# Page scores of the sample tokens with queries stationary in column quarters, turned back with identity columns

## The chip, the cores and the metric

One NeuronCore of a Trainium2 chip runs the kernel. The metric is the device time of one execution in microseconds. Its engines are TensorE (PE in the profile; its weight loads are PEld), VectorE (DVE), ScalarE (ACT), GpSimd (POOL) and SyncE (SP), which here issues most of the DMAs. Each works its own queue in order; semaphores tie them together.

## The reference, cut to what matters

A decoder step with two layers: a gated MLP mixer, then stick-breaking attention, each with a SwiGLU FFN, for 1024 prompt tokens and 8 x 4 sample tokens. The change is in the attention of the sample tokens (8 samples, 4 tokens each, 16 heads of 64, 256 past keys in two pages of 128):

```python
def stick_breaking(q, k, v, bias, q_pos, k_pos):
    z = jnp.einsum('bthd,bshd->bhts', q, k).astype(jnp.float32) * (HEAD_DIM ** -0.5) \
        + bias.astype(jnp.float32)[None, :, None, None]
    causal = k_pos[None, :] < q_pos[:, None]
    log_beta = jax.nn.log_sigmoid(z)
    log_rest = jnp.where(causal, jax.nn.log_sigmoid(-z), 0.0)
    after = lax.cumsum(log_rest, axis=3, reverse=True) - log_rest
    a = jnp.where(causal, jnp.exp(log_beta + after), 0.0)
    out = jnp.einsum('bhts,bshd->bthd', a, v.astype(jnp.float32))
    return out.astype(q.dtype)
...
            k_past = cache_k[page_table].reshape(DB, past, N_HEADS, HEAD_DIM)
            v_past = cache_v[page_table].reshape(DB, past, N_HEADS, HEAD_DIM)
            k_all = jnp.concatenate([k_past, k_s], axis=1)
...
        ys = stick_breaking(q_s, k_all, v_all, b_sb_bias[j], qpos_s, kpos_s).reshape(DB, L, D_MODEL) @ b_w_o[j]
```

## The kernel before, in words

Attention works on eight pairs of heads (`pair(p, c)` for pairs 0 to 6, `last_pair` for 7), written out by hand as one list of calls per engine. A pair holds the prompt's attention in twelve steps s (0 to 11): `scores` (PE), `biased` (ScalarE), `capped` (VectorE), `exp_part` and `log_part` (ScalarE), `softplus`, `softplus_high` and `softplus_low` (VectorE), `take_later` and `carry` (PE), `logits` (VectorE), `weights` (ScalarE), `a_low` (VectorE), `values` (PE). Between them PE computes the next pair's k, q and v in nine chunks c0 to c8 (`x_turn(("c", n))`, L1536, 24 matmuls each), and turns blocks by matmuls with the identity: finished k and v chunks (k0 to k2, v0 to v2, L1489) and the sample tokens' key pages (p0 to p3, four pages each, L1553). In the last pair nine u units of the output projection (L1547) take the chunks' place after v0. All chunks and turnings use one PSUM bank, `aux[:, 0]`, one after the other: each waits until the one before it in `X_ORDER` has been copied out, by ScalarE for p, k and v (`turned`, L2145 to L2165) and by VectorE for c (`chunk_evicted`, L3012).

The sample tokens of a pair use the other bank, `aux[:, 1]`, whose first 192 columns are `zs`: three blocks of 64, for page 0, page 1 and the new tokens; 64 is 8 samples x 2 heads x 4 tokens. `sample_start` seeds them with the bias (L1563) and a mask (L1566). A page set p0 to p3, turned and copied into `k_page_t[:, rnd % 2]`, holds both pages of two samples. `sample_scores(p, c, rnd)` adds to `zs`: for each page one matmul with the 128x128 block of turned keys as weights and the sample's 8 columns of `q_blk` moving (L1500). Round 3 adds the scores against the new tokens' own keys `k_s` (L1504). VectorE's `sample_capped` (L3075), ScalarE's `sample_log` (L2210, L2212), VectorE's `sample_softplus` (L3079), PE's `sample_later` (L1571 to L1576), ScalarE's `sample_weights` (L2216), PE's `sample_values` (L1588), ScalarE's `sample_rows` (L2220, into `s_row`), PE's `sample_turned` (L1597) and VectorE's `sample_out` (L3045) follow. `sample_values` puts 32 weight columns into each column quarter of PE and streams 128 columns through it; its result lies in columns 256 to 511 of the same bank.

float32 matmuls with float32 operands appear as two records each in the trace. Semaphores that matter: `s_scored` (one per round), `aux_out` (copies out of the shared bank), `s_out`, `s_turned`. `SC` is 64, `DL` 4, `DB` 8, `PAGES` 2, `PG` 4, `P` 128.

## Time and profile before

| What | us |
|---|---|
| median of three runs | 2614.57 |
| lowest and highest of them | 2613.02, 2615.01 |
| the profiled execution's own time | 2614.33 |
| its span in the trace | 2612.5 |
| PE busy in the span | 2525.5 |
| VectorE busy | 1698.9 |
| ScalarE busy | 1000.5 |

Attention's pairs lie between 1110 and 1795 us of the span; the rest is the mixer, the two FFNs and the norms. A record's start and duration are in us; matmuls overlap in the pipeline, so that their durations sum to more than the time they take, and the difference of two starts is the better price. The chain view cuts the overlap away: its pieces follow each other. Idle time in brackets names who released the engine; "issue" is time in which the engine waited for nothing that the trace shows, such as the issue of a DMA by that engine.

### The profile page before, as it was taken

The numbers are of one execution on the slowest core, as the hardware profiler recorded it, in microseconds if no ns is written. First come the engines' busy times: TensorE is split into PE (matmuls) and PEld (weight loads), VectorE is DVE, ScalarE is ACT, GpSimd is POOL, SyncE is SP. The second block draws the span as 40 slices with busy tenths as digits, with TensorE's granted clock in tenths as the row PEclk, the third lists the DMA queues.
The fourth block names the chain that finished last, engine by engine and source line by source line (L and its number), as shares of the span: only waits on it lengthen the run. The fifth ranks groups of instructions, "written<-read, shape, count | busy, mean of one in ns | idle before, by whom it ended". The sixth has DMA issues, their size and how long they took to land.

```text
span 2612.5 us, 44346 instructions
## 1 busy us (share of the span) xinstructions
PE 2525.5 (97%) x17835; PEld 2411.5 (92%) x17835; DVE 1698.9 (65%) x1937; ACT 1000.5 (38%) x1480; POOL 978.7 (37%) x616
## 2 busy tenths in 40 slices
PE   8999989999999999999999999999989999999997
PEld 7989988999999999988888888879889999999997
DVE  4244497556666766778788878885785545567565
ACT  4222153222221111377777777774432222221113
POOL 4643435878985876000000000000245555552110
PEclk9999999999999999999999999999999999999999
DMA  4111223544445664422222231244222222234211
GB/s 132 42 42 34 74 76 96 174 151 158 152 146 216 221 219 152 152 86 84 82 74 80 89 99 61 88 129 160 82 82 82 66 88 77 82 139 162 94 66 75
DMA packets 271134, 284.93 MB, mean 109 GB/s; under 512 B 14810, under 2 KB 213778, under 8 KB 270930
## 3 DMA queue, kind: packets, MB, share of 16 engines
q1 hardware_dynamic: 252770, 272.79, 31.8%
q10 hardware_dynamic: 18160, 9.31, 1.2%
q8 instruction: 141, 2.31, 0.4%
q14 instruction: 63, 0.52, 0.1%
HBM read 195.37 MB, written 86.67 MB: 108 GB/s over the span
## 4 chain that ended last, share of the span: by engine, by line
PE 73%; DVE 10%; issue 3%; ACT 2%; POOL 1%; DMA 1%; ACTq 0%; SPq 0%; DVEq 0%; POOLq 0%
PE ps L1318 24%; PE ps L1407 16%; PE aux L1536 8%; PE aux L1318 4%; PE ps L1146 4%; PE ps L1453 3%; PE ps L1481 3%; PE ps L1435 2%; PE ps L1801 2%; PE ps L1465 2%; DVE s_lo L2833 1%; PE aux L1500 1%; PE aux L1547 1%; DVE h L2924 1%; DVE sp_part_odd L2984 1%
## 5 line engine op out<-in xcount | busy, mean ns | idle before, releaser
L1318 PE MATMUL ps<-s_hi,ring 128*128 128x264 f32 x2016 | 382.0, 287 | 19.1 <-DVE h L2770 8.0
L1065 POOL TENSOR_TENSOR ring<-w_raw,ring 128x512 fp32r<-128x512 f32 x44 | 79.2, 1799 | 844.4 <-ACT ring L1969 844.4
L1318 PEld LDWEIGHTS ps<-s_hi,ring 128*128 128x128 f32 x2016 | 320.4, 191 | 21.7 <-DVE h L2770 8.4
L1407 PE MATMUL ps<-s_hi 128*128 128x352 f32 x1008 | 326.8, 324 | 11.2 <-DVE h L2932 4.5
L1407 PE MATMUL ps<-s_hi,s_lo 128*128 128x352 f32 x1008 | 325.1, 323 | 0.0
L1407 PE MATMUL ps<-s_lo,s_hi 128*128 128x352 f32 x1008 | 323.7, 321 | 0.0
L1318 PE MATMUL ps<-s_lo,ring 128*128 128x264 f32 x1008 | 288.9, 287 | 0.0
L2932 DVE TENSOR_TENSOR h<-h,ps 128x1056 f32<-128x1056 f32 x144 | 180.3, 1253 | 144.2 <-PE ps L1407 142.9
L1065 POOL TENSOR_TENSOR ring<-ring_plain,ring 128x512 fp32r<-128x512 f32 x90 | 132.6, 1491 | 270.4 <-DVE w_hi_plain L2613 228.4
L1969 ACT CAST ring<-ring_plain 128x512 fp32r<-128x512 f32 x90 | 52.0, 621 | 435.4 <-DVE ring_plain L2606 432.7
L1407 PEld LDWEIGHTS ps<-s_hi 128*128 128x128 f32 x1008 | 189.0, 187 | 16.0 <-DVE h L2932 7.9
L1318 PEld LDWEIGHTS ps<-s_lo,ring 128*128 128x128 f32 x1008 | 193.4, 192 | 0.0
L1146 PE MATMUL ps<-near_hi,w_hi 128*128 128x352 f32 x576 | 187.3, 325 | 4.7 <-DVE near_lo L2423 4.7
L1407 PEld LDWEIGHTS ps<-s_hi,s_lo 128*128 128x128 f32 x1008 | 190.4, 189 | 0.0
L1407 PEld LDWEIGHTS ps<-s_lo,s_hi 128*128 128x128 f32 x1008 | 189.6, 188 | 0.0
L2003 ACT CAST s_hi<-a_plain 128x2112 fp32r<-128x2112 f32 x22 | 43.3, 1967 | 381.0 <-PE ps L1407 335.2
L1146 PE MATMUL ps<-near_hi,w_lo 128*128 128x352 f32 x576 | 187.3, 325 | 0.0
L1146 PE MATMUL ps<-near_lo,w_hi 128*128 128x352 f32 x576 | 187.2, 325 | 0.0
L1536 PE MATMUL aux<-in_hi,w_hi 128*128 128x384 f32 (+1 forms) x528 | 172.7, 327 | 1.5 <-issue 0.7
L1536 PE MATMUL aux<-in_lo,w_hi 128*128 128x384 f32 (+1 forms) x528 | 170.3, 322 | 0.0
L1536 PE MATMUL aux<-in_hi,w_lo 128*128 128x384 f32 (+1 forms) x528 | 169.8, 322 | 0.0
L1318 PE MATMUL ps<-a_hi,ring 128*128 128x264 f32 x736 | 142.4, 286 | 4.0 <-DVE h L2770 3.5
(386 smaller groups left out, 6843.9 us busy)
## 6 DMA issues: line engine op xcount, KB each, us to landing
hid_kept<-h SPq DMA_DIRECT2D x44, 528.0 KB, 6.1
a_plain<-hid_kept SPq DMA_DIRECT2D x44, 528.0 KB, 5.5
w_raw<-in_w_gate_dram SPq DMA_DIRECT2D x44, 512.0 KB, 4.9
w_hi<-kept_hi SPq DMA_DIRECT2D x30, 512.0 KB, 4.0
w_lo<-kept_lo SPq DMA_DIRECT2D x30, 512.0 KB, 5.3
h_kept<-h SPq DMA_DIRECT2D x24, 528.0 KB, 3.4
h<-h_kept SPq DMA_DIRECT2D x24, 528.0 KB, 6.4
w_raw<-in_w_down_dram SPq DMA_DIRECT2D x24, 512.0 KB, 4.4
```

The costliest lines, as they stand in the source:

```text
L1065: gp.tensor_tensor(lo, src, as32(hi), ALU.subtract).then_inc(part_ready, 1)
L1146: last = mm(out[:, c, 0:CH], w[:, ks], x[:, k, c * CH:c * CH + CH], start=(k == 0 and n == 0), stop=(k == KT - 1 and n == 2))
L1318: last = mm(pairs[bank][:, c, 0:QC], w[:, ks], x[:, k, c * QC:c * QC + QC], start=(fresh and k == 0 and n == 0), stop=(k == HK - 1 and n = ...
L1407: last = mm(out[:, c, 0:CH], w[:, ns], x[:, c * CH:c * CH + CH], start=(f == 0 and m == 0), stop=(f == 1 and m == 2))
L1435: last = mm(ps[:, e, c0:TB], kq[rows, c, kn, P * j:P * j + P], kq[rows, c, qn, TB * b + c0:TB * b + TB], start=(m == 0), stop=(m == 2 and ...
L1453: last = mm(ps[:, 2 + e, c0:TB], neg_tri_r[:], sp_parts[s % 2][:, x, e, c0:TB], start=(first and x == 0), stop=(x == 1), skip_group_check= ...
L1465: last = mm(ps[:, 2 + e, c0:TB], neg_rest_r[:], sp_parts[s % 2][:, x, e, c0:TB], start=False, stop=(x == 1), skip_group_check=True)
L1481: last = mm(ps[:, 4 + e, c0:TB], v_part[:, j, 2 * e:2 * e + 2, :].rearrange("p n d -> p (n d)"), a_part[:, x, e, c0:TB], start=(first and ...
L1536: last = mm(xb[:, 0:CW[chunk]], w[:, ks], x[:, k, cols], start=(k == 0 and m == 0), stop=(k == KT - 1 and m == 2), skip_group_check=True)
L1801: last = mm(out[:, c, 0:CH], w[:, ks], x[:, k, c * CH:c * CH + CH], start=(k == first_k and m == 0), stop=(k == KT - 1 and m == 2))
L1969: nc.scalar.copy(hi, src).then_inc(part_hi, 1)
L2932: vec.tensor_tensor(chunks(h[:, n, :]), chunks(h[:, n, :]), out, ALU.add).then_inc(tile_out, 1)
```

## The change

The page scores are computed the other way round. A round's four matmuls now take `q_blk` as weights, the 8 columns of up to four samples (32, 24, 16 or 8 columns), each in a column quarter of its own, and stream the 128 keys of a turned page; their result `z_turned` has a row for each of those queries and a column for each key. Of the queries loaded beside a page only those of the page's own sample are used later. Round rnd writes columns 256 + 128 x (rnd % 2) onward of the bank. After rounds 1 and 3 ScalarE copies two rounds' results to SBUF (`z_rows_out`), into `s_row` and into a part of `k_page_t[:, 0]` called `z_late`; round 2 waits for the first copy, since it writes to the same place. `sample_summed` then seeds `zs` as before, and for each round uses the copied rows as weights with 32 columns of the identity moving, which picks the wanted queries and turns them back, adding them to `zs`; the matmul with `k_s` follows, and a new semaphore `s_summed` is raised. What waited for `s_scored` to use or free `zs`, `q_blk` and `k_page_t` across pairs now waits for `s_summed`. `sample_start` goes from between p1 and carry(0) (last pair: after v1) to inside `sample_summed`. In `pair` VectorE's `sample_capped` moves from behind softplus(6) to behind logits(6). In `last_pair` round 2 moves behind values(3).

```diff
+        z_late = k_page_t[:, 0, 0:2, :]
...
-            sync.wait_ge(s_scored, 4 * PAIRS)
+            sync.wait_ge(s_summed, PAIRS)
...
             def sample_scores(p, c, rnd):
 
                 pe.wait_ge(aux_out, aux_at(p, ("p", rnd), not isinstance(p, int) or p < PAIRS - 1) + 1)
+                if rnd == 0:
+                    pe.wait_ge(q_blk_done, 3 * p + 3)
+                elif rnd == 2:
+                    pe.wait_ge(z_rows_in, 2 * p + 1)
                 for i in range(PG):
-                    b, j = divmod(PG * rnd + i, PAGES)
-                    at = j * SC + b * 2 * DL
-                    last = mm(zs[:, at:at + 2 * DL], k_page_t[:, rnd % 2, i, :], q_blk[:, b, :],
-                              start=False, stop=False, skip_group_check=True)
-                if rnd == 3:
-                    pe.wait_ge(k_s_done, p + 1)
-                    last = mm(zs[0:RS, 2 * SC:3 * SC], k_s[:, c, :], q_blk[:].rearrange("p b l -> p (b l)"),
-                              start=False, stop=False, skip_group_check=True)
+                    b = (PG * rnd + i) // PAGES
+                    wide = min(4, DB - b)
+                    last = mm(z_turned[32 * i:32 * i + 2 * DL * wide, rnd % 2, :],
+                              q_blk[:, b:b + wide, :].rearrange("p b l -> p (b l)"),
+                              k_page_t[:, rnd % 2, i, :], start=True, stop=True, skip_group_check=True)
                 last.then_inc(s_scored, 1)
 
+            def sample_summed(p, c):
+
+                pe.wait_ge(z_rows_in, 2 * p + 2)
+                sample_start(p, c)
+                picked = ident[:].rearrange("p (m j x) -> p j m x", m=2, j=PAGES)[:, :, :, 0:2 * DL]
+                z_at = zs[:, 0:2 * SC].rearrange("p (j m l) -> p j m l", j=PAGES, l=2 * DL)
+                for rnd in range(4):
+                    rows = s_row if rnd < 2 else z_late
+                    mm(z_at[:, :, 2 * rnd:2 * rnd + 2, :], rows[:, rnd % 2, :], picked,
+                       start=False, stop=False, skip_group_check=True)
+                pe.wait_ge(k_s_done, p + 1)
+                mm(zs[0:RS, 2 * SC:3 * SC], k_s[:, c, :], q_blk[:].rearrange("p b l -> p (b l)"),
+                   start=False, stop=False, skip_group_check=True).then_inc(s_summed, 1)
+
...
+                    if r == 0 and (not isinstance(p, int) or p > 0):
+                        act.wait_ge(s_summed, p)
...
+            def z_rows_out(p, part):
+                act.wait_ge(s_scored, 4 * p + 2 * part + 2)
+                if part == 0 and p > 0:
+                    act.wait_ge(s_turned, p)
+                nc.scalar.copy(s_row[:] if part == 0 else z_late,
+                               aux[:, 1, 2 * P:4 * P].rearrange("p (h k) -> p h k", h=2)).then_inc(z_rows_in, 1)
...
                 exp_part(p, c, 4)
+                z_rows_out(p, 0)
                 log_part(p, c, 4)
...
             def q_block(p):
                 if not isinstance(p, int) or p > 0:
-                    dve.wait_ge(s_scored, 4 * p)
+                    dve.wait_ge(s_summed, p)
...
             def sample_capped(p):
-                dve.wait_ge(s_scored, 4 * p + 4)
+                dve.wait_ge(s_summed, p + 1)
```

In `last_pair` ScalarE has `z_rows_out(p, 0)` behind the copy of p3 and `z_rows_out(p, 1)` behind log(5), and PE has `sample_summed` behind v0.

The first place that counts is on PE, pair 1, from the turning of p1 to the v1 turning. L1553 turns pages, L1563 and L1566 are the seed, L1465 is carry(0), L1489 the v1 turning. Before:

```order
L1553 MATMUL aux<-ident,k_page 128x128 [waits kp_in1,chunk_out]
L1553 MATMUL aux<-ident,k_page 128x128 x3
L1563 MATMUL aux<-s_bias,neg_ones 128x192 [waits s_out,q_blk_done]
L1566 MATMUL aux<-s_mask,ident 32x64
L1465 MATMUL ps<-sp_part,neg_rest_r 128x128 [waits t_done]
L1465 MATMUL ps<-sp_part,neg_rest_r 128x128 x3
L1489 MATMUL aux<-ident,staged 128x128 [waits chunk_out,aux_out]
L1489 MATMUL aux<-ident,staged 128x128 x2
```

Now (the lines have moved: L1572 turns pages, L1469 is the carry, L1493 the v1 turning):

```order
L1572 MATMUL aux<-ident,k_page 128x128 [waits kp_in1,chunk_out]
L1572 MATMUL aux<-ident,k_page 128x128 x3
L1469 MATMUL ps<-sp_part,neg_rest_r 128x128 [waits t_done]
L1469 MATMUL ps<-sp_part,neg_rest_r 128x128 x3
L1493 MATMUL aux<-ident,staged 128x128 [waits chunk_out,aux_out]
L1493 MATMUL aux<-ident,staged 128x128 x2
```

The two seed matmuls are gone from between p1 and the v1 turning, which waits for p1's copy (`aux_out`).

The second place is on PE in pair 1 behind chunk c5 (its last matmul is the first row), up to take_later(6). Before, with L1435 and L1440 for scores(8):

```order
L1536 MATMUL aux<-in_hi,w_lo 128x288
L1435 MATMUL ps<-kq 128x128 [waits zb_done]
L1435 MATMUL ps<-kq 128x128 x5
L1440 MATMUL ps<-mask_b,ident_b 128x128 x2
L1453 MATMUL ps<-sp_part,neg_tri_r 128x512 [waits sp_split]
```

Now, with L1439 and L1444 for scores(8):

```order
L1555 MATMUL aux<-in_hi,w_lo 128x288
L1582 MATMUL aux<-s_bias,neg_ones 128x192 [waits s_out,q_blk_done,z_rows_in]
L1585 MATMUL aux<-s_mask,ident 32x64
L1521 MATMUL aux<-ident,s_row 128x2x16 x2
L1521 MATMUL aux<-ident,k_page_t 128x2x16 x2
L1524 MATMUL aux<-q_blk,k_s 32x64 [waits k_s_done]
L1439 MATMUL ps<-kq 128x128 [waits zb_done]
L1439 MATMUL ps<-kq 128x128 x5
L1444 MATMUL ps<-mask_b,ident_b 128x128 x2
L1457 MATMUL ps<-sp_part,neg_tri_r 128x512 [waits sp_split]
```

The seed, four identity matmuls (L1521) and the `k_s` matmul (L1524) stand ahead of scores(8), and the first of them waits for `z_rows_in`.

The third place is ScalarE in pair 1 from weights(5) on (L2127 and L2128; now L2146 and L2147) over k_high(1) and exp(7) to biased(8). Before:

```order
L2127 ACTIVATE a_part<-zb 128x1024 [waits pv_done,t_done]
L2128 ACTIVATE zb<-zb 128x1024
L2155 CAST kq<-staged 128x384 [waits z_done,chunk_out]
L2134 ACTIVATE sp<-sp 128x1024 [waits m_done]
L2140 ACTIVATE sp<-sp 128x1024 [waits e_done]
L2117 ACTIVATE zb<-ps,pair_bias 128x128 [waits a_split,z_done]
```

Now:

```order
L2146 ACTIVATE a_part<-zb 128x1024 [waits pv_done,t_done]
L2147 ACTIVATE zb<-zb 128x1024
L2174 CAST kq<-staged 128x384 [waits z_done,chunk_out]
L2153 ACTIVATE sp<-sp 128x1024 [waits m_done]
L2233 COPY k_page_t<-aux 128x256 [waits s_scored]
L2159 ACTIVATE sp<-sp 128x1024 [waits e_done]
L2136 ACTIVATE zb<-ps,pair_bias 128x128 [waits a_split,z_done]
```

L2233 is `z_rows_out(p, 1)`, writing `z_late`, a part of `k_page_t`; it stands between exp(7) and log(7), and `sample_summed` on PE waits for it.

## Rows read from the trace of the kernel before

**Rows 1.** Page, part 1: busy us (share of the span) xinstructions.
```profile
PE 2525.5 (97%) x17835; PEld 2411.5 (92%) x17835; DVE 1698.9 (65%) x1937; ACT 1000.5 (38%) x1480; POOL 978.7 (37%) x616
```

**Rows 2.** Windows, one pair: us, then each engine's busy us (instructions), granted clock, DMA.
```profile
1279.00:1363.50 84.50, 83.37 (x572) 72.29 (x572) 68.08 (x105) 62.00 (x101) 0.00 (x0) 1.00 0.26 82
```

**Rows 3.** Chain that ended last, pair 0: start us, us, what.
```profile
1182.01 0.27 PE aux L1571 x2
1182.28 0.17 PE aux L1573 x2
```

**Rows 4.** The same chain in pair 2.
```profile
1292.14 0.52 PE aux L1563 x2
1292.66 0.22 PE aux L1566 x2
...
1293.47 0.35 PE aux L1489 x3
...
1322.04 0.79 PE aux L1500 x8
...
1326.95 0.23 PE aux L1504 x2
...
1332.40 0.48 PE ps L1435 x6
...
1335.43 0.37 ACT k_row L2147
...
1357.31 1.45 PE aux L1588 x48
```

**Rows 5.** Timeline of PE: start us, us, engine, line, what [idle before <-releaser].
```profile
1358.35 0.40 PE L1588 MATMUL aux<-v_row,s_wide 128*32 128x128 f32 x8
1358.69 0.97 PE L1453 MATMUL ps<-sp_part,neg_tri_r 128*128 128x384 f32 x4
```

**Rows 6.** Timelines around ScalarE's copies of turned keys, pair 2.
```profile
1282.91 0.44 PE L1489 MATMUL aux<-ident,staged 128*128 128x128 f32 x2 [0.62 <-ACT k_page_t L2165]
...
1292.23 0.59 ACT L2165 COPY k_page_t<-aux 128x512 f32<-128x512 f32 x1 [0.42 <-PE aux L1553]
```

**Rows 7.** Timelines of ScalarE (pair 2) and PE (pair 3) at the third turning.
```profile
1303.85 1.06 ACT L2140 ACTIVATE sp<-sp 128x1024 f32<-128x1024 f32 x1 [1.40 <-issue]
1304.82 0.57 ACT L2165 COPY k_page_t<-aux 128x512 f32<-128x512 f32 x1
...
1390.01 0.44 PE L1536 MATMUL aux<-in_hi,w_hi 128*128 128x384 f32 x1 [0.20 <-ACT k_page_t L2165]
```

**Rows 8.** Timeline of ScalarE, pair 2, before scores(8); last row the copy of s_row.
```profile
1326.88 1.25 ACT L2117 ACTIVATE zb<-ps,pair_bias 128x512 f32<-128x512 f32 x2
1328.40 1.06 ACT L2127 ACTIVATE a_part<-zb 128x1024 fp32r<-128x1024 f32 x1 [0.27 <-PE ps L1481]
...
1330.72 1.06 ACT L2134 ACTIVATE sp<-sp 128x1024 f32<-128x1024 f32 x1
1331.81 1.06 ACT L2140 ACTIVATE sp<-sp 128x1024 f32<-128x1024 f32 x1
...
1358.82 0.38 ACT L2220 COPY s_row<-aux 128x256 f32<-128x256 f32 x1
```

**Rows 9.** Last pair: chain, timelines of PE and VectorE, then windows as in rows 2.
```profile
1740.56 1.58 PE ps L1435 x5
1742.14 0.84 PE aux L1489 x3
...
1735.54 1.19 PE L1481 MATMUL ps<-a_part,v_part 128*128 128x512 f32 x4 [2.04 <-DVE a_part L2989]
...
1740.60 0.36 DVE L3075 TENSOR_SCALAR s_wide<-aux 128x192 f32<-128x192 f32 x1 [1.64 <-PE aux L1504]
...
1745.64 0.36 DVE L3079 TENSOR_TENSOR s_wide<-aux,s_wide 128x192 f32<-128x192 f32 x1 [1.26 <-ACT s_wide L2212]
...
1736.70:1740.10 3.40, 3.40 (x13) 3.02 (x12) 2.26 (x2) 3.40 (x5) 0.00 (x0) 0.51 0.61 214
```

More of the change, by code:

```diff
@@ L566, in yoco_step @@
         s_scored = sem("s_scored")
+        z_rows_in = sem("z_rows_in")
+        s_summed = sem("s_summed")
         s_e = sem("s_e")
@@ L1422, in _ @@
             o_turned = aux[:, 1, 0:2 * P].rearrange("p (h r) -> p h r", h=2)
+            z_turned = aux[:, 1, 2 * P:4 * P].rearrange("p (h k) -> p h k", h=2)
             def scores(p, c, s):
@@ L1619, in pair @@
                 x_turn(p, c, ("p", 1), True)
-                sample_start(p, c)
                 carry(p, c, 0)
@@ L1655, in pair @@
                 x_turn(p, c, ("c", 5), True)
+                sample_summed(p, c)
                 scores(p, c, 8)
@@ L1695, in last_pair @@
                 x_turn(p, c, ("v", 1), False)
-                sample_start(p, c)
                 scores(p, c, 3)
@@ L1714, in last_pair @@
                 sample_scores(p, c, 1)
-                sample_scores(p, c, 2)
                 carry(p, c, 3)
@@ L1718, in last_pair @@
                 values(p, c, 3)
+                sample_scores(p, c, 2)
                 take_later(p, c, 4)
@@ L1722, in last_pair @@
                 x_turn(p, c, ("v", 0), False)
+                sample_summed(p, c)
                 carry(p, c, 4)
@@ L2282, in pair @@
                 exp_part(p, c, 7)
+                z_rows_out(p, 1)
                 log_part(p, c, 7)
@@ L2348, in last_pair @@
                 turned(p, c, ("p", 3), False)
+                z_rows_out(p, 0)
                 biased(p, c, 6)
@@ L2352, in last_pair @@
                 log_part(p, c, 5)
+                z_rows_out(p, 1)
                 turned(p, c, ("v", 0), False)
@@ L3142, in pair @@
                 softplus(p, c, 6)
-                sample_capped(p)
                 softplus_high(p, c, 6)
@@ L3149, in pair @@
                 logits(p, c, 6)
+                sample_capped(p)
                 softplus(p, c, 7)
```

## The prediction

> **What bounds the kernel now.** I read the busy table first: PE is busy 2525.5 of 2612.5 us and nothing else passes two thirds [rows 1]. That says where time lies, not what an edit in attention is worth, so the next view is the window of one head pair: 84.5 us long, PE busy 83.37 of it, VectorE 68.08, ScalarE 62.00, clock 1.00 [rows 2]. PE has about 1 us of air per pair. But PE busy is the sum of many pieces that wait in order for ScalarE copies and for VectorE, so the third view is the chain of waits through one pair with the timelines beside it [rows 4, 6 to 8]. The question for each saving is: how far behind PE does the next releaser stand?
>
> Pairs 1 to 6 repeat; I work on pair 2, and s is a step (0 to 11).
>
> **What the diff removes and adds on PE.** Four rounds of page scores (L1500, four matmuls each, two records per matmul) lie on the chain with 0.79 us each [rows 4]. In their place come four rounds with 32 columns of stationary operand and 128 streamed. The nearest row is the sample values (L1588), of just that shape: 48 records in 1.45 us, that is 1.45/6 = 0.24 us for eight [rows 4]; the last eight start at 1358.35 and the next full-width matmul starts at 1358.69, 0.34 us later [rows 5]. A round that stands alone pays entry and exit, so I take 0.35 us (0.24 to 0.35): each round gives back 0.79 - 0.35 = 0.44 us, four give 1.76.
>
> The Trainium skill (TensorEngine Tiling (Array Packing), Overview and Key Properties) offers up to a fourfold gain where the small dimension is 32 or less, and says that changing the tiling mode drains the engine. By the fourfold gain a round would be 0.20 us; by the 0.34 us of the last eight it is not, and the second rule is the one the row bears out. The difference would be 0.6 us of PE work per pair.
>
> The seed (`sample_start`, L1563 and L1566) costs 0.52 + 0.22 = 0.74 us [rows 4]; it is not removed but moved, from between p1 and carry(0) to just ahead of scores(8). The small matmul with `k_s` (0.23 us, [rows 4]) moves to the same place. New are four matmuls with identity columns: 128x128 weights, 32 moving columns. The bounds are 0.17 us (128x128 weights, 64 columns) and 0.27 us (128 columns) [rows 3]; the page matmuls at 0.79/4 = 0.20 us have the same weights and 8 columns, and I take that. So `sample_summed` is 0.74 + 4 x 0.20 + 0.23 = 1.77 us in one piece, 1.87 with a restart after a wait: v1's kind of turning is 0.35 us for three matmuls in the flow [rows 4], but 0.44 for two after a wait [rows 6].
>
> By PE's own work a pair gains 1.76 + 0.74 + 0.23 - 1.77 = 0.96 us. Now where each piece goes.
>
> **Seed out of the way before v1: -0.40 us.** carry(0) and the v1 turning come 0.74 us earlier, from 1293.47 to 1292.73 [rows 4]. The v1 turning shares its bank with p1, whose copy ends at 1292.23 + 0.59 = 1292.82 [rows 6]; that copy waited for p1 itself and cannot come earlier. So PE starts at about 1292.88, 0.59 earlier, and pays some 0.19 for the restart: -0.40 (range -0.59 to -0.30). Pair 0 has the same copy late relative to PE; there I count nothing.
>
> **Rounds 0 and 1: nothing.** Both stand between the v0 turning and chunk c3. c3 needs the bank that p2's copy frees. ScalarE's line there is: v_row copy as soon as v0 is turned, two DMA issues (it idles 1.40 us for them), the log of step 3 at 1303.85, then the k_page_t copy at 1304.82 to 1305.39 [rows 7]. None of it waits for rounds 0 or 1. In pair 3 PE already waits 0.20 us for this copy [rows 7]. PE would be 0.88 us early and waits 0.9 to 1.1 us instead: 0 on the path.
>
> **Rounds 2 and 3 and the k_s matmul: -0.55 us.** From the end of values(3) at 1322.04 PE saves 2 x 0.44 + 0.23 = 1.11 us up to the end of c5 (before: 1332.40, [rows 4]), so c5 would end at 1331.29. But `sample_summed` first waits for `z_rows_out(p, 1)`, which ScalarE has behind weights(5), k_high and exp(7). That line started at 1328.40 after 0.27 us idle for values(4) [rows 8]; with values(4) earlier it moves by these 0.27 and no more, since the activation ahead (1326.88 to 1328.13) is pinned. The copy stands where the log stood, 1331.81 - 0.27 = 1331.54 (0.1 earlier at best, since it needs nothing of exp(7)), and has the size of the s_row copy, 0.38 us [rows 8]: PE sees it at about 1331.85. It stands ready at 1331.29 and waits 0.56. Of 1.11 us 0.55 are left (0.45 to 0.75).
>
> **sample_summed ahead of scores(8): +1.87 us** (1.7 to 2.3). All in front of scores(8), take_later(6), values(5) and the k2 turning. ScalarE's k_row copy at 1335.43 [rows 4] waits for that turning, and behind it the chain runs over weights(6), VectorE's a_low(6) and the split of step 7 back to PE: nothing in it starts by anything else, so the delay passes whole.
>
> **The rest costs nothing.** `z_rows_out(p, 0)`, 0.38 us of ScalarE after exp(4), is covered by the idle before its next k_row copy; if that cover were gone it would cost 0.38 us a pair. VectorE's cap of the sample scores moves behind logits(6), in front of a_low(6), where VectorE waits for ScalarE anyway (cover gone: 0.3 us). ScalarE's p0 copy, VectorE's `q_block` and SyncE's loads of h now wait for `s_summed`, all long after it; behind SyncE's wait stand only loads that the output projection needs.
>
> **Sum for a pair.** -0.40 + 0 - 0.55 + 1.87 = +0.92 us, six times = +5.5. Pair 0: -0.55 + 1.87 = +1.3.
>
> **Last pair.** Round 2 now comes after values(3), round 3 is shorter, but the sum of the scores comes after scores(7) and the v0 turning. VectorE's `sample_capped` (L3075) already waits 1.64 us for PE there [rows 9], with logits(4) and step 5 queued behind it. PE's new load ahead of it: scores(7) 1.58, v0 0.84 (both at the half clock, [rows 9]), round 2 0.5, `sample_summed` without the k_s matmul about 1.9 with part at half clock; minus about 1.0 on round 3 and 0.4 from the seed: +3.4 us. VectorE idles 1.26 us for the log in the same row of work [rows 9], which absorbs that much: +2.1 (1 to 4).
>
> **Total:** 5.5 + 1.3 + 2.1 = +8.9 us. The profiled execution has a span of 2612.5 and a time of 2614.33; the median is 2614.57. So span 2621.4, median 2623.5. With the low ends per pair (-0.59 - 0.75 + 1.7 = +0.36) it is 6 x 0.36 + 0.9 + 1 = +4; with the high ones (-0.30 - 0.45 + 2.3 = +1.55) it is 9.3 + 1.9 + 4 = +15.
>
> **Rivals.** (a) *PE's work decides.* If the copies came early enough, each pair would gain 0.96 us: 8 x 0.96 = 7.7, time 2606.9. For it: PE 83.37 busy of 84.5. Against it: PE already waits for exactly the copy behind rounds 0 and 1; it decides only if p2's copy ended by 1304.4 instead of 1305.39 and the second ScalarE copy by 1331.3 instead of 1331.85. That the quarters don't stream at once is no rival of weight: 48 records of L1588 fit into 1.45 us [rows 4]. Chance 0.08.
> (b) *About even.* The waits are smaller than worked out, or ScalarE's DMA issues are shorter when they meet less traffic (part of rounds 0 and 1 comes through): about -0.9 to +0.3 per pair, time 2610 to 2618. The point where it turns is one: rounds 0 and 1 through by 0.9 us. Chance 0.20.
> (c) *The forecast*, +4 to +15: chance 0.60.
> (d) *The clock.* In the last pair a wait of 2.04 us is followed by a stretch with the granted clock at 0.51 [rows 9]: 1.2 instead of 2.4 GHz. Chunk c3 would now have a wait of about 1 us in each pair. If that lowered the clock, each pair would run 3.4 us or more of PE work at half speed, +1.7 to +3.4: with the forecast +21 to +33, time 2636 to 2647. Against it: the wait of 0.62 before v2 [rows 6] lowers nothing. Chance 0.10; 0.02 is left for others.
>
> **How the numbers follow.** The likeliest case gives 2623.5. Leaving out (a) and most of (d) and taking in most of (b), the range is 2612 to 2631. A measurement here tells apart 0.2%, 5.2 us. Faster by more: (a), 0.08. Within: most of (b) and the low edge of (c), 0.27. Slower: 0.65.
>
> **What would show it.** Right: in the profile after, PE waits near 1 us before chunk c3 for k_page_t; a PE wait of 0.4 to 0.7 us before the seed for a ScalarE copy; identity matmuls near 0.2 us; a pair of 85.4 us. Wrong: no wait at c3 and a pair of 83.6 us (a); granted clock under 1.00 in pairs 1 to 6 (d). The weakest numbers are the restart after c5 and the last pair.

## The result and the profile after

The changed kernel takes 2627.37 us (median of 6, 2626.37 to 2629.76) against 2614.3 of the kernel before on the same chip (6 runs, 2613.02 to 2615.6): ratio 1.0051, 95% interval 1.004 to 1.0062. It is 13 us slower. Its profiled execution has a span of 2626.1 us (before 2612.5).

The page, part 1, of the changed kernel (columns as in [rows 1]):

```profile
PE 2529.1 (96%) x17899; PEld 2399.3 (91%) x17899; DVE 1702.1 (65%) x1937; ACT 1002.8 (38%) x1496; POOL 978.6 (37%) x616
```

PE's busy time rises by 3.6 us and the span by 13.6, so that 10 us of the loss are idle time of PE. The windows of pairs 2 and 3 (start to start of the first page turning; columns as in [rows 2], the last three being granted clock, DMA share, GB/s):

```profile
1285.42:1370.73 85.31, 83.07 (x580) 70.03 (x579) 67.89 (x105) 62.13 (x103) 0.00 (x0) 1.00 0.26 82
1370.73:1457.36 86.63, 84.64 (x579) 71.20 (x578) 67.90 (x105) 62.13 (x103) 0.00 (x0) 0.98 0.26 81
```

The same distance in the kernel before is 84.47 and 84.33 us. All pairs, from the first page turning of one to that of the next, in us (sum: from pair 0's to the last pair's):

| pair | 0 | 1 | 2 | 3 | 4 | 5 | 6 | sum |
|---|---|---|---|---|---|---|---|---|
| before | 81.04 | 84.25 | 84.47 | 84.33 | 84.08 | 84.27 | 85.23 | 587.67 |
| changed | 83.65 | 85.03 | 85.31 | 86.63 | 85.03 | 84.98 | 85.76 | 596.39 |

+8.72 us lie in these seven pairs and +2.64 in the last one (its first turning to the output projection: 92.34 and 94.98 us). Another 2.02 us were there before attention began (1116.74 against 1114.72), in code that is the same; over all kernels of this study that start varies from 1114.43 to 1118.13, so I count it as no part of the change. Up to there the changed kernel's execution has five stretches of 3.4 us at the lower clock and that of the kernel before four; one more costs up to 1.7 us. 8.72 + 2.64 + 2.02 = 13.38 of the 13.6.

The chain that ended last, pair 2 of the changed kernel (start us, us, what); the lines answer to [rows 4] and [rows 7]. L1493 is the v1 turning, L1508 a round of page scores, L1555 a chunk, L1582 and L1585 the seed, L1521 the identity matmuls, L1524 the `k_s` matmul, L2233 `z_rows_out`:

```profile
1287.80 0.48 ACT k_page_t L2186
...
1297.64 0.60 ACT k_page_t L2186
...
1298.28 0.55 PE aux L1493 x3
...
1309.96 0.58 ACT k_page_t L2186
...
1336.53 0.27 ACT k_page_t L2233
...
1336.84 0.59 PE aux L1582 x2
...
1338.89 0.48 PE ps L1439 x6
```

Three times the chain goes over ScalarE's copies of turned keys: ahead of the v2 turning, of the v1 turning and of chunk c3. In the kernel before it does so twice, and not ahead of v1:

```profile
1282.38 0.48 ACT k_page_t L2165
...
1304.82 0.58 ACT k_page_t L2165
```

Ahead of the seed it now comes from `z_rows_out` (the row 1336.53; `z_late` is a part of `k_page_t`). The seed starts at 1336.84 and scores(8) at 1338.89: `sample_summed` takes 2.05 us of PE. What PE waits for in attention (1110 to 1810 us: total, times, longest), first in the changed kernel:

```profile
PE aux L1493 <- ACT k_page_t L2186: 6.4, 13, 0.7
PE aux L1555 <- ACT k_page_t L2186: 4.9, 8, 0.9
...
PE aux L1582 <- ACT k_page_t L2233: 2.3, 8, 0.9
...
PE ps L1457 <- DVE sp_part_odd L3016: 1.3, 8, 0.2
```

and in the kernel before:

```profile
PE aux L1489 <- ACT k_page_t L2165: 3.7, 6, 0.6
PE ps L1453 <- DVE sp_part_odd L2984: 2.4, 9, 0.4
...
PE aux L1536 <- ACT k_page_t L2165: 0.6, 3, 0.3
```

Three waits have grown or are new: ahead of the v1 turning (6 became 13 waits: the v1 turnings joined the v2 turnings), ahead of chunk c3 (L1555) and ahead of the seed (L1582). The timeline of PE in pair 2 shows the last two with what surrounds them (idle time before in brackets):

```profile
1306.88 0.42 PE L1508 MATMUL aux<-k_page_t,q_blk 128*32 128x128 f32 x8
1307.23 0.97 PE L1457 MATMUL ps<-sp_part,neg_tri_r 128*128 128x384 f32 x4
...
1310.58 0.44 PE L1555 MATMUL aux<-in_hi,w_hi 128*128 128x384 f32 x1 [0.91 <-ACT k_page_t L2186]
...
1336.84 0.59 PE L1582 MATMUL aux<-s_bias,neg_ones 1*128 1x192 f32 x2 [0.20 <-ACT k_page_t L2233]
...
1337.59 0.63 PE L1521 MATMUL aux<-ident,s_row 128*128 128x32 f32 x4
1338.05 0.61 PE L1521 MATMUL aux<-ident,k_page_t 128*128 128x32 f32 x4
1338.59 0.30 PE L1524 MATMUL aux<-q_blk,k_s 128*32 128x64 f32 x2
```

From start to start a round takes 0.35 us, the four identity matmuls 1.00.

Pairs 0 and 3 have grown more than the rest (2.61 and 2.30 us against 0.53 to 0.95) for another reason, which the granted clock shows. Windows of pair 3 and pair 0 (columns as above), then the timeline of PE in pair 3:

```profile
1424.24:1427.65 3.41, 3.41 (x15) 2.71 (x12) 0.91 (x1) 0.63 (x2) 0.00 (x0) 0.50 0.47 190
1168.24:1171.65 3.41, 3.41 (x12) 2.33 (x12) 2.62 (x4) 0.36 (x2) 0.00 (x0) 0.50 0.16 65
```

```profile
1423.69 0.30 PE L1524 MATMUL aux<-q_blk,k_s 128*32 128x64 f32 x2
...
1424.65 2.06 PE L1457 MATMUL ps<-sp_part,neg_tri_r 128*128 128x512 f32 x4
```

A quarter of a microsecond behind `sample_summed` (it ends at 1423.99) PE's clock fell to half, 1.2 GHz, for a stretch of 3.4 us; take_later took 2.06 us there and 1.18 in pair 2. Pair 3 is 1.6 us longer than pair 4. In the kernel before no pair from 0 to 6 has such a stretch.

### The profile page after: what moved, and what is told of

Its sections match the earlier page's. It is cut to its first block, busy times and chain, and to the rows that moved or that the text cites. A ratio compares the mean times of both kernels' runs of the same rounds, so it can differ in the third digit from the quotient of the medians.

```text
span 2626.1 us, 44514 instructions
## 1 busy us (share of the span) xinstructions
PE 2529.1 (96%) x17899; PEld 2399.3 (91%) x17899; DVE 1702.1 (65%) x1937; ACT 1002.8 (38%) x1496; POOL 978.6 (37%) x616
## 4 chain that ended last, share of the span: by engine, by line
PE 69%; DVE 9%; ACT 5%; issue 4%; DMA 1%; POOL 1%; ACTq 1%; SPq 0%; DVEq 0%; POOLq 0%
PE ps L1321 25%; PE ps L1410 16%; PE aux L1555 7%; PE aux L1321 4%; PE ps L1149 4%; PE ps L1457 2%; PE ps L1485 2%; PE ps L1820 2%; PE ps L1439 2%; PE ps L1469 1%; PE aux L1566 1%; ACT zb L2147 1%; ACT a_part L2146 1%; DVE h L2956 1%; DVE s_lo L2865 1%
## 5 line engine op out<-in xcount | busy, mean ns | idle before, releaser
L1555 PE MATMUL aux<-in_hi,w_hi 128*128 128x384 f32 (+1 forms) x528 | 172.8, 327 | 5.5 <-ACT k_page_t L2186 4.9
L1555 PE MATMUL aux<-in_lo,w_hi 128*128 128x384 f32 (+1 forms) x528 | 170.3, 323 | 0.0
L1555 PE MATMUL aux<-in_hi,w_lo 128*128 128x384 f32 (+1 forms) x528 | 169.8, 322 | 0.0
```

Of the source, the lines that this page charges most:

```text
L1555: last = mm(xb[:, 0:CW[chunk]], w[:, ks], x[:, k, cols], start=(k == 0 and m == 0), stop=(k == KT - 1 and m == 2), skip_group_check=True)
```

## The experiments

All were timed against the kernel before on the same chip; ratios are to it, with their 95% interval. Names in b_ are edits of the kernel before, in a_ of the changed one.

### Is the cheap round worth anything, and where?

`b_r01` takes most of rounds 0 and 1 out of the kernel before, `b_r23` the same of rounds 2 and 3 (the latter shown; three quarters of these rounds' page scores are left out):

```diff
-                for i in range(PG):
+                for i in range(PG if rnd < 2 else 1):
```

> The kernel before with one matmul instead of four in rounds 0 and 1 of the page scores (three quarters of those scores are left out): 6 x 0.20 = 1.2 us of PE work less per pair. Theory (PE waits for ScalarE's copy of p2 before chunk c3): 0 to -2 us in all, and a wait of about 1.2 us before c3 in every pair. Rival (PE's work decides): 8 x 1.2 = -9.6 us and no such wait.

> The kernel before with one matmul instead of four in rounds 2 and 3 (three quarters of those scores are left out), again 1.2 us of PE work less per pair. Theory (nothing late between p3 and scores(8)): most of it arrives, -6 to -9 us in all. Rival (ScalarE's steps 4 to 7 are as late as its copy of p2): 0 to -2 us.

`b_r01`: 2615.07 us, ratio 1.000 (0.999 to 1.001), the seven pairs sum to 587.67 as before. `b_r23`: 2606.64 us, 0.9967 (0.9955 to 0.9979), sum 580.33, pairs 2 to 5 from 82.94 to 83.12. The same saving (a round goes from 0.79 us to 0.14, 1.3 for two) is worth nothing in rounds 0 and 1, and in rounds 2 and 3 the sum falls by 7.3, 1.05 a pair; pairs 2 to 5 alone fall by 1.25 on average. The timelines of PE and ScalarE of `b_r01` say why:

```profile
1304.00 0.72 PE L1481 MATMUL ps<-a_part,v_part 128*128 128x256 f32 x4
1306.26 0.44 PE L1536 MATMUL aux<-in_hi,w_hi 128*128 128x384 f32 x1 [1.54 <-ACT k_page_t L2165]
```

```profile
1303.61 1.01 ACTq L2186 DMA_DIRECT2D out_dram<-v_row  x1
1304.67 1.06 ACT L2140 ACTIVATE sp<-sp 128x1024 f32<-128x1024 f32 x1 [1.50 <-issue]
1305.63 0.57 ACT L2165 COPY k_page_t<-aux 128x512 f32<-128x512 f32 x1
```

PE arrives 1.5 us early at c3 and waits for a copy that stands behind two DMA issues and a log on ScalarE. So the copy that PE waits for in [rows 7] was the limit already.

### Which ScalarE instruction holds PE up?

`a_log3` puts the copy of p2 ahead of the log of step 3; `a_rows1` puts the second `z_rows_out` ahead of weights(5):

```diff
-                log_part(p, c, 3)
                 turned(p, c, ("p", 2), True)
+                log_part(p, c, 3)
```

```diff
+                z_rows_out(p, 1)
                 weights(p, c, 5)
                 k_high(p, c, 1)
                 exp_part(p, c, 7)
-                z_rows_out(p, 1)
```

> The changed kernel, in pairs 0 to 6 ScalarE copies p2 ahead of log(3) instead of behind it. The copy ends about 0.95 us earlier. Theory (this copy swallowed rounds 0 and 1): the wait before c3 goes and each pair is 0.8 to 1.0 us shorter, -5.5 to -7 us against the changed kernel, ratio to before about 1.0025. Rival (the next wait takes it, since log(3) and with it VectorE's step 3 come 0.6 us later): 0 to -2 us against the changed kernel.

> The changed kernel, in pairs 0 to 6 ScalarE's second copy of score rows stands ahead of weights(5) instead of behind exp(7), some 3 us earlier. Theory (PE waits for it, and the low clock in pairs 0 and 3 comes with this wait): no wait before the seed, clock 1.00 in pairs 0 to 6, 0.3 to 0.6 us less per pair plus 1 to 3 us of half clock, -3 to -6 us against the changed kernel. Rival (weights(5) pushed 0.3 us later costs as much as the wait): within 1 us of the changed kernel, and the low clock may stay.

`a_log3`: 2628.5 us, 1.0049 (1.0036 to 1.0063). Its two undisturbed pairs of full length are 84.37 and 84.33 us, some 0.7 less than in the changed kernel, near the theory's 0.8 to 1.0. Pairs 2, 4, 5 and 6 are 85.83 to 87.28 long and the sum rises to 598.71: each of the four has a stretch at the lower clock that begins 52.5 to 55.5 us into the pair, behind `sample_summed` (a fifth stands at the start of pair 0). Pair 2's in the windows view:

```profile
1335.81:1339.22 3.41, 3.41 (x14) 2.69 (x11) 1.11 (x1) 0.63 (x2) 0.00 (x0) 0.50 0.46 187
```

The clock is not all of it: in pair 5 one DMA issue of ScalarE took 2.44 us and PE waited 1.42 at c3, and in pair 2 PE waited 1.01 for VectorE's `sp_part_odd`. So the copy was the limit at c3, and lifting it alone brought nothing in the total of this kernel: the stretches and these two waits outweighed it. That the edit itself makes more stretches is not shown; their number differs between executions of the same code (below). `a_rows1`: 2627.85 us, 1.0055 (1.0042 to 1.0069). The wait at the seed is gone. Pairs 1 to 3 are 85.06, 84.57 and 84.75 long, on average 0.3 less than the undisturbed pairs of the changed kernel (85.09) and 0.1 to 0.8 more than in the kernel before. Pair 5 is 86.59, since one DMA issue of ScalarE took 2.60 us there and PE waited 2.47 at c3. The theory that the low clock comes with the wait is out: pair 4 (86.25) has a stretch right behind the block, with no wait ahead of it. The total is within 1 us of the changed kernel, as the rival had it: the second `z_rows_out` is no lever.

### Where should the new PE work stand?

`a_seed` brings the seed forward, ahead of round 1 in pairs 0 to 6, where PE has the wait for p2's copy coming. In this kernel the seed doesn't reach the scores, since the later rounds open groups of their own in its bank, so the bias and mask of the sample scores are left out of the result. `a_late` leaves the seed in `sample_summed` but puts that behind scores(9), so that the k2 turning and scores(8) go first; VectorE's cap moves behind `softplus_high(7)`:

```diff
                 x_turn(p, c, ("c", 5), True)
-                sample_summed(p, c)
...
                 scores(p, c, 9)
+                sample_summed(p, c)
                 carry(p, c, 6)
```

> The changed kernel, in pairs 0 to 6 the seed (0.74 us) stands ahead of round 1 instead of in front of the identity matmuls. Theory (everything ahead of scores(8) passes whole, everything ahead of c3 is swallowed by PE's wait of 0.7 to 0.9 us there): 0.74 us less per pair, 85.0 to 84.3 in undisturbed pairs, -5 us in all and more if stretches of half clock go with the seed. Rival (the time ahead of scores(8) is not what counts, since ScalarE's step 7 is late there anyway): less than 0.2 us per pair.

> The changed kernel, in pairs 0 to 6 sample_summed stands behind scores(9) instead of ahead of scores(8), so that the k2 turning no longer waits for it; VectorE's cap of the sample scores stands behind softplus_high(7). Theory (PE's wait of 0.15 to 0.4 us for step 7 is all the air behind k2, the rest of the 2.0 us is paid there as PE work): 0.2 to 0.5 us less per pair, -1.5 to -3.5 us. Rival (the whole delay of the chain was the price): 1.5 us less per pair, -10 us. If low clock comes from the block of small matmuls behind a wait, it becomes rarer here.

`a_seed`: 2623.04 us, 1.0027 (1.0017 to 1.0037), sum 588.8, pairs 1 to 5 from 84.25 to 84.53; PE's wait at c3 falls from 4.9 us in total to 0.4. Of the 7.6 us that its seven pairs are shorter than those of the changed kernel the span keeps 4.8: its last pair, whose code is the same, took 2.6 us longer. `a_late`: 2626.74 us, 1.0036 (1.0022 to 1.0049), sum 590.17, pairs 1 to 5 from 84.46 to 84.8. Neither has a stretch at the lower clock in pairs 0 to 6. Each place is worth 0.4 to 0.7 us a pair by itself, plus the stretches. `a_late`'s span is only 1.1 us shorter than that of the changed kernel, though its seven pairs are 6.2 shorter: attention began 1.4 us later, its last pair was 1.6 longer, with 10.2 us at the lower clock in two stretches where the changed kernel had 3.4, and the stages after it 2.1 longer.

### The last pair, and all of it together

`a_lastcap` moves only VectorE's cap of the last pair, behind logits(4) and o_low(5):

```diff
                 o_low(4)
-                sample_capped(p)
                 logits(p, c, 4)
                 o_low(5)
+                sample_capped(p)
```

> The changed kernel, in the last pair VectorE's cap of the sample scores stands behind logits(4) and o_low(5) instead of ahead of them. Theory (the cap's wait for s_summed held logits(4) and step 5 back): attention ends 1.5 to 2.5 us earlier. Rival (the wait for the log of the sample scores or the half clock is what held the last pair): less than 0.7 us.

2624.75 us, 1.0037 (1.0025 to 1.005). The interval overlaps that of the changed kernel (1.004 to 1.0062), so that the times alone do not settle it; the pair does. The last pair takes 92.21 us to the output projection, 2.8 less than in the changed kernel and what it took before (92.34); the theory had 1.5 to 2.5. In the six kernels of this study that have the new scheme with the cap in its old place the last pair takes 94.93 to 97.54 us (3.4 us at the lower clock in the two shortest, 13.7 in the longest), in the four that move it 91.93 to 92.22. The timelines of VectorE, first the changed kernel, then `a_lastcap`:

```profile
1753.64 0.36 DVE L3107 TENSOR_SCALAR s_wide<-aux 128x192 f32<-128x192 f32 x1 [4.12 <-PE aux L1524]
1753.91 1.21 DVE L3028 TENSOR_TENSOR zb<-ps,zb 128x1024 f32<-128x1024 f32 x1
```

```profile
1750.15 1.23 DVE L3028 TENSOR_TENSOR zb<-ps,zb 128x1024 f32<-128x1024 f32 x1 [0.41 <-PE ps L1457]
...
1754.29 0.36 DVE L3107 TENSOR_SCALAR s_wide<-aux 128x192 f32<-128x192 f32 x1 [1.75 <-PE aux L1524]
```

The logits stood behind a cap that waited 4.12 us (before: 1.64, [rows 9]).

`a_best` is `a_seed`, `a_late` and `a_lastcap` in one, with the same part left out as in `a_seed`. `a_good` is the version that leaves nothing out: in pairs 0 to 6 the seed stands at the end of round 1, and rounds 2 and 3 don't open groups of their own. In the last pair, other than its expectation says, the seed stays in `sample_summed`:

```diff
-                              k_page_t[:, rnd % 2, i, :], start=True, stop=True, skip_group_check=True)
+                              k_page_t[:, rnd % 2, i, :], start=not early or rnd < 2, stop=True,
+                              skip_group_check=True)
...
+                if early and rnd == 1:
+                    last = sample_start(p, c)
```

> The changed kernel with the seed ahead of round 1, sample_summed behind scores(9), and in the last pair VectorE's cap behind logits(4) and o_low(5). Theory: the terms add, -0.74 - 0.3 per pair and -2 in the last: about -9 us against the changed kernel, ratio to before 1.000 to 1.003. Rival (PE's work is less than before by 0.75 us per pair and now decides): 0.996 to 0.998.

> The changed kernel whole, nothing left out. Against it three moves: the two seed matmuls stand at the end of round 1, behind its four matmuls, in pairs 0 to 6 and the last pair, and the matmuls of rounds 2 and 3 no longer open a group of their own; sample_summed (now identity and k_s alone) stands behind scores(9) with VectorE's cap behind softplus_high(7); in the last pair VectorE's cap stands behind logits(4) and o_low(5). The theory: what a_seed, a_late and a_lastcap gave each, added as in a_best, holds when the seed is kept: pair lengths 83.6 to 83.9 us against 84.98 to 86.63 in the changed kernel, first O-projection matmul near 1791.5, 2609 to 2612.5 us, ratio to the kernel before 0.998 to 1.000. The rival: the seed inside round 1 holds round 1's release to ScalarE by its own 0.6 us, the copy of round 1 comes later, and c3 waits as long as before: the gain of a_seed (0.6 to 0.75 a pair) goes, pairs 84.2 to 84.5, 2614 to 2617 us, ratio 1.000 to 1.002.

`a_best`: 2610.95 us, 0.999 (0.9981 to 0.9999), sum 583.81. `a_good`: 2611.29 us, 0.9985 (0.9976 to 0.9994), sum 583.6, against 596.39 in the changed kernel and 587.67 before. `a_best` gained 16 us on the changed kernel where the theory had 9: its pairs 1 to 5 (83.57 to 83.95) are 1.3 shorter than the undisturbed ones there, not 1.04, and the two stretches are gone. With the seed where PE would wait, the sum where nothing urgent is behind it, and the cap off VectorE's line, the same arithmetic beats the kernel before by about 4 us, and no pair from 0 to 6 has a stretch at the lower clock. The rival, that the seed inside round 1 holds up ScalarE and c3, is out. The timeline of PE, pair 2 of `a_good`; then its window:

```profile
1303.10 0.42 PE L1508 MATMUL aux<-k_page_t,q_blk 128*32 128x128 f32 x8
1303.46 0.59 PE L1586 MATMUL aux<-s_bias,neg_ones 1*128 1x192 f32 x2
1303.97 0.29 PE L1589 MATMUL aux<-s_mask,ident 32*32 32x64 f32 x2
1304.20 0.73 PE L1485 MATMUL ps<-a_part,v_part 128*128 128x256 f32 x4
1304.77 0.34 PE L1559 MATMUL aux<-in_hi,w_hi 128*128 128x384 f32 x1
```

```profile
1279.95:1363.37 83.42, 82.47 (x580) 70.01 (x578) 67.99 (x105) 61.94 (x103) 0.00 (x0) 1.00 0.26 84
```

Chunk c3 (L1559) follows with no wait; in the changed kernel it waited 0.91 us at this place.

### What the identity matmuls cost

`a_ident1` runs one of the four, which leaves three quarters of the sample scores out of the result:

```diff
-                for rnd in range(4):
+                for rnd in range(1):
```

> The changed kernel with three of the four identity matmuls of each sample_summed left out (the turned-back scores of three of four column quarters are not added, so three quarters of the sample scores are left out of the result; it is for its time alone). It prices the block by itself. The theory: the block stands on TensorE's path whole, so that 3 x 0.25 us go in each of eight pairs: 6 us less than the changed kernel, and where the stretches at the lower clock around this block go with it, up to 8: 2619 to 2622 us, ratio 1.002 to 1.003. The rival: what decides is the chain to sample_capped and the waits at the seed, not the matmuls: under 2 us less, 2625.5 to 2627.5, ratio 1.0045 to 1.005.

2621.53 us, 1.0025 (1.0016 to 1.0034): 5.8 us less than the changed kernel. Its pairs 1 to 5 are 84.32 to 84.58 (mean 84.42), those of the changed kernel without a stretch 84.98 to 85.31 (mean 85.09): 0.67 of the 0.75 us taken out arrive. It has no stretch in pairs 0 to 6. The block is on the path nearly whole.

### A wait that both kernels have

`a_good_bias` and `b_bias` move one line of VectorE at a pair's start in `a_good` and in the kernel before:

```diff
+                pair_bias_in(p, c)
                 if past:
                     softplus_high(q, o, 11)
                 chunk_evicted(p, c, 0, True)
                 if past:
                     softplus_low(q, o, 11)
-                pair_bias_in(p, c)
```

> a_good with one line moved: at a pair's start VectorE fills in the pair's bias first, ahead of what stood before it. In the changed kernel's trace ScalarE stands idle for 3.98 us at a pair's start for that bias before the tenth weights of the pair before, and TensorE waits 0.62 us ahead of v2 for ScalarE's next copy. The theory: ScalarE starts that much earlier, the wait of 0.62 goes in six pairs and in part in the first, 2 to 4 us less than a_good, 2606 to 2610 us, ratio 0.997 to 0.9985. The rival: VectorE's other work at the pair's start is late by the bias's own time (some 0.3 us) and TensorE waits for that instead: within 1 us of a_good.

> The kernel before with the same one line moved as in a_good_bias: at a pair's start VectorE fills in the pair's bias first. It tells how much of a_good_bias has to do with the change. The theory: the wait of TensorE ahead of v2 stands in both kernels and goes here as there: 2 to 4 us less than the kernel before, 2610 to 2612.5 us, ratio 0.9985 to 0.9993. The rival: in the kernel before the wait ahead of v2 passes on into a later wait for ScalarE or VectorE within the pair: within 1 us of before, ratio 0.9996 to 1.0004.

`a_good_bias`: 2605.16 us, 0.9968 (0.9956 to 0.998), sum 575.85, pairs 1 to 5 from 82.33 to 82.54. `b_bias`: 2608.41 us, 0.9974 (0.9965 to 0.9984), sum 581.87. Both gained more than the theory said, 6.1 us on `a_good` and 7.1 on the kernel before where it had 2 to 4; both rivals are out. Timelines of ScalarE and PE in pair 2, first `a_good`:

```profile
1280.75 0.85 ACT L2150 ACTIVATE a_part<-zb 128x768 fp32r<-128x768 f32 x1 [3.97 <-DVE pair_bias L3096]
```

```profile
1281.06 1.17 PE L1457 MATMUL ps<-sp_part_odd,neg_tri_r 128*128 128x512 f32 x4
1282.85 0.44 PE L1493 MATMUL aux<-ident,staged 128*128 128x128 f32 x2 [0.62 <-ACT k_page_t L2190]
...
1283.37 0.97 PE L1485 MATMUL ps<-a_part,v_part 128*128 128x384 f32 x4
```

then `a_good_bias`:

```profile
1277.11 0.85 ACT L2150 ACTIVATE a_part<-zb 128x768 fp32r<-128x768 f32 x1 [2.76 <-PE ps L1485]
```

```profile
1278.64 1.17 PE L1457 MATMUL ps<-sp_part_odd,neg_tri_r 128*128 128x512 f32 x4
1279.65 0.38 PE L1493 MATMUL aux<-ident,staged 128*128 128x128 f32 x2
...
1279.89 0.94 PE L1485 MATMUL ps<-a_part,v_part 128*128 128x384 f32 x4
```

From take_later to values PE took 2.31 us with the wait and 1.25 without, and to within 0.01 us the same in each of pairs 1 to 6: a wait shown as 0.62 cost 1.06. From take_later to the turning it is 1.79 against 1.01 us, from the turning to values 0.52 against 0.24. That is the term which the theory had too small. The pairs of `a_good_bias` sum to 6.0 us less than those of `b_bias`, but its time is only 3.3 less and the intervals overlap: that the changed kernel, so arranged, is faster than the old one with the same line moved is likely from the pairs, not settled by the times.

## Why the prediction was right, point by point

The forecast was 2623.5 us, +8.9, the likeliest rival (c) with +4 to +15; measured are 2627.37 and +13. Positions are counted from the start of a pair's first page turning, in pair 2: 1285.42 in the changed kernel (rows above), and in the kernel before 1280.01, from its timeline of PE, where the v1 turning and c3 are (scores(8) at 1332.40 stands in [rows 4]):

```profile
1280.01 0.60 PE L1553 MATMUL aux<-ident,k_page 128*128 128x128 f32 x4
...
1293.31 0.51 PE L1489 MATMUL aux<-ident,staged 128*128 128x128 f32 x3
...
1305.44 0.44 PE L1536 MATMUL aux<-in_hi,w_hi 128*128 128x384 f32 x1
```

| term | forecast, us | measured, us |
|---|---|---|
| seed away ahead of v1 | -0.40 | 13.30 to 12.86: -0.44 |
| rounds 0 and 1 | 0, with a wait of 0.9 to 1.1 at c3 | wait 0.91; c3 at 25.43, now 25.16 |
| rounds 2, 3 and `k_s`, to the start of the seed | -0.55 | (51.42 - 25.16) - (52.39 - 25.43) = -0.70 |
| `sample_summed` | +1.87 | 2.05 |
| to scores(8) | +0.92 | +1.08 |
| to the end of the pair | +0.92 | +0.84; pairs 1, 4, 5: +0.78, +0.95, +0.71 |
| pair 0 | +1.3 | +2.61, with a stretch at the lower clock |
| last pair | +2.1 | +2.64 |

**Rounds.** 0.35 us was taken and 0.35 came. The Trainium skill (TensorEngine Tiling (Array Packing), Overview) allows up to a fourfold gain, which gives an estimate of 0.20 us; the row does not show it. I also read a drain between tiling modes out of the 0.34 us of [rows 5]; that was too much, since no row here tells one from the ordinary entry and exit of a short group. Rounds 0 and 1 were worth nothing, which `b_r01` shows by itself, and `b_r23` shows that rounds 2 and 3 are worth nearly their whole price (1.25 of 1.3 us in pairs 2 to 5) as long as nothing new waits behind them. The -0.44 at v1 was down to -0.27 at c3: ScalarE idled 1.53 us for its DMA issues ahead of the log there, and 1.40 before [rows 7].

**The wait for `z_rows_out`.** With -0.40 and -0.55 the seed should start at 52.39 - 0.95 = 51.44; it starts at 51.42. The shown wait is 0.20 us, not 0.56: the copy came when it was due (by the sum it should end at 51.84 - 0.40 = 51.44; the timeline of ScalarE has it from 51.01 for 0.36 us), but c5 ended at 51.22, not at 51.28 - 0.40 = 50.88, since PE had lost part of the -0.40 again ahead of c3. The releaser set the time, as forecast, and the size of the wait ahead of it said nothing of the sum. `a_rows1` bears that out from the other side: without the wait at the seed its pairs 1 to 3 gain 0.3 on average.

**The block** was under-priced: an identity matmul is 0.25 us there, not 0.20. I took the row with the same weights and 8 columns [rows 4]; the upper bound with 128 columns was 0.27 [rows 3]. `a_ident1` shows that the block passes nearly whole, as forecast. Behind scores(8) I had the delay passing whole; 0.24 us of it was given back, in pair 2 by the wait for `sp_part_odd`, 0.42 us before and 0.17 now (2.4 in all before, 1.3 now).

**The last pair.** The place was right (VectorE's cap with the logits queued behind it), as `a_lastcap` shows: moving that one call gives 2.8 us back. The size came out near, +2.64 for +2.1, by two errors that offset each other. I had the cap 3.4 us later; counted from the pair's first turning it is 2.30 later (1753.64 - 1713.13 against 1740.60 - 1702.39), although the seed waits 0.93 us there for the second copy, which I had not counted. And I let VectorE's idle 1.26 us ahead of `sample_softplus` absorb its part. It does go, but the loss passes another way, over logits(4) to PE, whose carry(4) waits 1.58 us for it, and back:

```profile
1755.18 1.97 PE L1469 MATMUL ps<-sp_part,neg_rest_r 128*128 128x512 f32 x4 [1.58 <-DVE zb L3028]
...
1763.01 1.22 DVE L3028 TENSOR_TENSOR zb<-ps,zb 128x1024 f32<-128x1024 f32 x1 [1.37 <-PE ps L1457]
```

The second row is logits(5), 49.88 us behind the pair's first turning, where it was 47.47 before. The traced last pair is also among the short ones of this code (94.93 to 97.54 us, above): here luck had a part.

**The clock** is the step that was wrong in its place. Rival (d) looked for a lower clock behind the new wait at c3 and gave it all pairs or none. It came in two of seven pairs, behind `sample_summed`, and cost about 1.6 us in pair 3 (`a_lastcap` has the same code in pairs 0 to 6: its pair 0, without a stretch, is 82.06 us long against 83.65, its pair 4, with one, 86.53 against 85.03); pairs 0 and 3 together lie 2.7 us over their terms (+2.61 and +2.30 for +1.3 and +0.92), while the other five lie 0.8 under theirs. Across the runs, the full block ahead of scores(8) (changed kernel, `a_log3`, `a_rows1`, `a_lastcap`: 28 pairs 0 to 6) had eight stretches that began 51.5 to 55.5 us into a pair, each 0.05 to 1.3 us behind the end of the block. Their number goes by the execution: two in the changed kernel and one in `a_lastcap`, with the same code up to there, four in `a_log3`, one in `a_rows1`. With the block shorter there (`a_seed`, `a_ident1`) or behind scores(9) (`a_late`, `a_best`, `a_good`, `a_good_bias`), 42 such pairs had none, nor had the 28 of the kernel before and its edits. The last pairs are left out, since the kernel before has such a stretch there too. With one traced execution of each kernel, all four of the one kind have a stretch and none of the other ten: that the block at that place lets the clock fall is shown by this count. What exactly in it does so is not: the wait ahead of it isn't needed (`a_rows1`), and no run took the block apart further. Chance had its part too, since the same code ahead of attention started it within 3.7 us from run to run.

So the total came out right by terms that were each within 0.2 us a pair, by a last pair that was near by luck, and 4 us above the forecast by the clock (2.7) and the start of attention (2.0), with small misses against each other.

## What to carry to other kernels

A saving is worth what the next releaser allows: take most of the work out of the place first (`b_r01`, `b_r23`) and see whether the span moves, before the cheaper form is written. Where a cheaper form needs an extra step, put that step where the engine is about to wait, not where it is late: the same arithmetic gave +13 us as placed and -4 us when moved by a few calls. And a short wait of TensorE can cost more than the idle time shown beside it.

## What the runs showed of the hardware

- A wait of 0.62 us shown ahead of two short matmuls cost 1.06 us from start to start of the matmuls around it, in six pairs alike. The idle time in brackets starts at the modelled end of the matmul before, and the two turnings behind the wait took 0.52 us up to the next matmul instead of 0.24.
- The block of small matmuls, 2.05 us with no idle time shown in it, was followed in 8 of 28 pairs by a stretch of 3.4 us at 1.2 GHz, while the waits of 0.62 and 0.91 us ahead of v2 and c3 were followed by none. The Trainium skill (TensorE: Matmul & The Clock Gate, A second HAM failure mode: psum-queue depth-cycling) tells of a kernel whose clock goes up and down through frequent short idles between groups of matmuls. The trace does not bear that out here: PE idled 0.20 us ahead of the block, in `a_rows1` not at all, and the stretch came in both. It is the block and not the wait that marks the place.
- The same code does not have the same stretches in each execution: two in pairs 0 to 6 of the changed kernel, one in those of `a_lastcap`. A kernel's traced execution alone doesn't tell whether an edit made them more or fewer.
- The issue of one DMA by ScalarE (the sample tokens' part of `v_row`, L2207) took 0.60 to 1.04 us in the changed kernel, but 2.44 us once in `a_log3` and 2.60 once in `a_rows1`; PE waited 1.42 and 2.47 us at c3 behind them.
- The Trainium skill (PSUM — Partial Sum Buffer, The four PSUM rules) says that a matmul that opens a group clears the accumulation marks of the whole bank in the quarters (32 partitions each) that it writes, so that an open group there starts afresh. No row shows it; by that rule `a_seed` loses the seed, and rounds 2 and 3 of `a_good` must not open groups. A cheap form that writes to a bank with an open sum thus ties down where the sum may begin.
- A round of four matmuls in column quarters, 128 columns each, costs 0.35 us alone; 48 records of the same shape in a row cost 0.24 for eight [rows 4].
